# A private accumulator bank and a late output step in the attention loops, against a rotating bank and an output step one pair earlier

## The chip, the cores and the metric

The kernel runs on one core of a Trainium2 chip. The metric is the device time of one execution in microseconds (us). The core's engines each work through a queue of their own in program order and are tied together by semaphores: TensorE (PE, with its weight loads shown apart as PEld), VectorE (DVE), ScalarE (ACT), GpSimd (POOL) and SyncE (SP, which here only issues DMAs).

## The reference, cut to what matters

The program is a stack of transformer layers on 512 tokens of width 1024. The change touches the attention parts alone, which all compute this for pairs of heads, with different queries, keys, masks and scales:

```
logits = einsum('bqhd,bkhd->bhqk', q, k) * scale        # 512 queries, 512 or 256 keys
logits = where(mask, logits, -inf)                      # none for the memory attention
p      = softmax(logits, axis=-1)
out    = einsum('bhqk,bkhd->bqhd', p, v)
```

Nothing of what is computed changes. The rest of the program (projections, a mixture of experts, two feed-forward layers, norms, one more attention called `diff` with code of its own) is the same text before and after.

## The kernel before, in words

Activations lie transposed in SBUF, feature by token. Matrix products with weights are done in three passes on a split into high and low parts (lines 490 to 492), and make up most of the time. Between them lie seven attention stages that share one set of functions: `mla_att` (4 pairs of heads), `dsa` (4), the memory attention `mem0` (2), `fox` (4), `nsa` (8), `mem1` (2) and `mem2` (2), 26 pairs in all.

One pair goes through these steps. PE makes the scores of both heads in three groups for causal stages (`products_pe`, line 993). DVE takes the row maxima in two batches, adding the mask and writing the scores to SBUF in the causal stages (`max_dve`, line 1078 or 1081), and turns them into negated biases at the end of each batch (line 1083). ACT takes the exponentials with their row sums, in the same two batches of four instructions (`exp_act`, line 1097). PE turns the probabilities, 20 blocks of 128x128 for a causal pair (`turn_pe`, line 1010). ACT and DVE copy the turned blocks out of PSUM, ACT the packs 0 and 2 of each head and DVE pack 1 (`turned_copy`, lines 1054 and 1056). PE multiplies them with the values, both heads in turn for each block of keys (`values_products_pe`, line 1029), and spreads the reciprocal row sums, which DVE has made (`sums_dve`, lines 1107 and 1109), over a bank (`sums_spread_pe`, line 1040). ACT copies that bank (line 1198), and DVE multiplies the product by it (line 1210): this is the output step of the pair.

The loops are a software pipeline written out by hand. PE at step s runs the scores of pair s, then the turning, values and spreading of pair s-1. `K.second` gives all stages but `mla_att` a second set of probability buffers, so that pair s may be written while pair s-1 is still being turned; in `mla_att` PE turns first and makes the next scores after that. At step s, ACT runs the output copy of pair s-2, the turned copies of pair s-1 (both heads) and the exponentials of pair s. DVE runs the first batch of maxima of pair s, the output product of pair s-2, the second batch, the turned copies of pair s-1 and the reciprocal sums of pair s-1. `me.tick` lets a side job run at that place: the top-k selection during `mla_att`, and the compressed branch during `nsa`, which has work for PE, ACT and DVE.

PSUM has eight banks. Seven rotate through a pool, `ps`: `take` gives the bank that was given back first and waits for what was named when it was given back. The eighth, `K.ACC` (line 341), holds the product with the values of every pair, so `values_products_pe` waits for the output step of the pair before. `ta` and `td` are pools of four and two SBUF tiles.

Of the kernel before, what the change touches and what calls it, by code (L numbers as in the profile page):

```python
# [11 lines left out]
F32R = mybir.dt.float32r  # L12
I32 = mybir.dt.int32
ACT = mybir.ActivationFunctionType
AX = mybir.AxisListType.X

T = 512
NQ = 4
D = 1024
DC = 8  # L20
# [266 lines left out]
class Kernel:  # L287

    def __init__(self, nc, ctx, dram):
# [3 lines left out]
        def sb(name, shape, dt=F32):  # L293
            return ctx.enter_context(nc.sbuf_tensor(name, shape, dt))
# [2 lines left out]
        with ExitStack() as own:  # L297
            self.hh = own.enter_context(nc.sbuf_tensor("hh", [128, DC, T], F32R))
        self.S_h = sb("S_h", [128, DC, T])
        with ExitStack() as own:  # L300
            self.hl = own.enter_context(nc.sbuf_tensor("hl", [128, DC, T], F32R))
        self.S_l = sb("S_l", [128, DC, T])
        self.raw = sb("raw", [128, RAW, 1024])
        self.wh = sb("wh", [128, HALVES, 1024], F32R)
        self.wl = sb("wl", [128, HALVES, 1024], F32R)
# [652 lines left out]
def pack_of(it, j):  # L958
    return [(p, c0) for p, pack in enumerate(packs(it)) for j_, _, c0 in pack if j_ == j][0]
# [55 lines left out]

def values_products_pe(K, me, a, p, pair):
    it = pair[0]
    bank = K.ACC
    if p:
        me.wait_ge("out", a, p - 1)  # L1020
    for h in range(2):
        for k in pair[h]["v_tok"]:
            me.wait_ge(*k)
    for j in range(it["nkey"]):
        i0 = j if it["causal"] else 0
        pk, c0 = pack_of(it, j)
        for h in range(2):
            me.wait_ge("PT", a, p, h, pk)
            mm = me.e.matmul(bank[64 * h:64 * h + 64, 128 * i0:T], pair[h]["v"](j),  # L1029
                             turned_at(K, a, it, p, h, pk)[:, c0:c0 + T - 128 * i0], start=j == 0, stop=j == it["nkey"] - 1)  # L1030
    mm.then_inc(*me.done("pv", a, p))


def sums_spread_pe(K, me, a, p):
# [52 lines left out]
def exp_act(K, me, a, p, it, b, first):  # L1087
    s = K.st_d("sd", a, p)
    for h in range(2):
        for i in batches(it)[b]:  # L1090
            w = it["width"](i)
            g, c = score_at(it, i)
            dst, n = probs(K, a, p, h, i)[:, 0:w], 4 * h + i
            me.wait_ge("nm", a, p, b)
            for k in buffer_free(K, a, it, p, h, first):
                me.wait_ge(*k)
            me.e.activation(dst, dst if it["mask"] else K.bank("S", a, p, h, g)[:, c], ACT.Exp, bias=s[:, 8 + n:9 + n],  # L1097
                            scale=it["scale"], accum_out=s[:, 16 + n:17 + n]).then_inc(*me.done("exp", a, p, h, i))
# [30 lines left out]
def pt_free(a, p, first):  # L1129
    return [("pv", a, p - 1)] if p >= 1 else list(first)  # L1130
# [19 lines left out]

def attention_act(K, me, a, items, first=(), pt_first=(), ticks=0):
    pairs = pairs_of(items)
    for step in range(len(pairs) + 2):
        p = step - 1
        if step > 1:
            scales_act(K, me, a, p - 1, pairs[p - 1][0])
        me.tick(ticks)
        if 0 <= p < len(pairs):
            for h in range(2):
                turned_copy(K, me, a, p, pairs[p][0], h, pt_free(a, p, pt_first))  # L1160
        for b in range(2):
            if step < len(pairs):
                exp_act(K, me, a, step, pairs[step][0], b, first)
        me.tick(ticks)
    me.alias("end", "act", a)


def attention_dve(K, me, a, items, first=(), pt_first=(), ticks=0):
    pairs = pairs_of(items)
    for step in range(len(pairs) + 2):  # L1170
        p = step - 1
        if step < len(pairs):
            me.take("sd", "sd", a, step)
        if 0 <= p < len(pairs) and not K.second[a]:
            for h in range(2):
                turned_copy(K, me, a, p, pairs[p][0], h, pt_free(a, p, pt_first))
        if step < len(pairs):
            max_dve(K, me, a, step, pairs[step][0], 0, first)
        if step > 1:
            out_dve(K, me, a, p - 1, pairs[p - 1][0])  # L1180
        if step < len(pairs):
            max_dve(K, me, a, step, pairs[step][0], 1, first)
        me.tick(ticks)
        if 0 <= p < len(pairs):
            if K.second[a]:
                for h in range(2):
                    turned_copy(K, me, a, p, pairs[p][0], h, pt_free(a, p, pt_first))
            sums_dve(K, me, a, p, pairs[p])
        me.tick(ticks)
    me.alias("end", "dve", a)  # L1190


def scales_act(K, me, a, p, it):
    if not it["add"]:
        for k in it["war"]:
            me.wait_ge(*k)
    me.wait_ge("rb", a, p)
    me.e.activation(whole_at(K, it), K.bank("rb", a, p), ACT.Copy).then_inc(*me.done("rbs", a, p))


def whole_at(K, it):

    return (K.S_l if it["add"] else K.O)[:, it["c"], :]


def out_dve(K, me, a, p, it):
    u = whole_at(K, it)
    me.wait_ge("rbs", a, p)
    me.wait_ge("pv", a, p)
    me.e.tensor_tensor(u, K.ACC, u, ALU.mult).then_inc(*me.done("out", a, p))  # L1210
    if it["add"]:
        add_out(K, me, ("added", a, p), it["c"], u, ("out", a, p))


def add_out(K, me, key, c, bank, ready):
# [2385 lines left out]
```

## Time and profile before

| | before |
|---|---|
| median of 3 runs | 2670.16 us (2668.06 to 2671.27) |
| the profiled execution's own time | 2668.06 us |
| its span in the profile | 2666.3 us |
| PE busy | 2362.9 us, 89% |
| DVE busy | 1290.3 us, 48% |
| ACT busy | 1070.6 us, 40% |
| POOL busy | 683.4 us, 26% |

The span is the time between the first and the last instruction that the profiler saw. A share of busy time is a mean over the whole program; inside the attention stages it is different, which the view of the stretches shows. PEclk is the clock that was granted to TensorE as a share of its full 2.4 GHz, so 0.50 is 1.2 GHz.

### The profile page before, as it was taken

What the parts mean: (1) busy time and instruction counts of PE and PEld (TensorE: products, weight loads), DVE (VectorE), ACT (ScalarE), POOL (GpSimd) and SP (SyncE); (2) the same over time, 40 slices, a digit from 0 to 9 for tenths busy, and PEclk for the clock granted to TensorE, in tenths of its full rate; (3) what the DMA queues carried; (4) which work ended last, traced back from release to release, by engine and by line L of the source; (5) the groups of instructions that cost most, each with busy time, mean ns of one, the idle gap of its engine ahead of it and who ended that gap; (6) DMA issues with size and microseconds to landing.
All of it is one profiled execution on the core that took longest, in us unless ns stands there. A gap on an engine that the chain in (4) does not pass through costs nothing.

```text
span 2666.3 us, 31087 instructions
## 1 busy us (share of the span) xinstructions
PE 2362.9 (89%) x11372; PEld 1863.9 (70%) x11372; DVE 1290.3 (48%) x2286; ACT 1070.6 (40%) x1888; POOL 683.4 (26%) x419
## 2 busy tenths in 40 slices
PE   5788889998899979989968999998986678999997
PEld 4551568886688767766757888886764566788886
DVE  3667553445699834345544433323336554434233
ACT  3222563435588825235334332222125533333221
POOL 2225122230000022410323332323620141333232
PEclk9799999988799989998978999998997788899998
DMA  4100002312699931120211222221210011222221
GB/s 179 48 24 16 32 26 98 111 64 95 248 397 385 362 107 56 63 83 6 72 48 48 92 98 95 95 103 48 86 64 1 32 64 48 68 99 93 97 95 56
DMA packets 71942, 260.11 MB, mean 98 GB/s; under 512 B 7984, under 2 KB 8112, under 8 KB 71408
## 3 DMA queue, kind: packets, MB, share of 16 engines
q1 hardware_dynamic: 66960, 239.41, 25.5%
q0 software_dynamic: 2672, 11.30, 1.1%
q10 hardware_dynamic: 2160, 7.42, 0.7%
q8 instruction: 92, 1.51, 0.2%
q14 instruction: 58, 0.48, 0.1%
HBM read 246.54 MB, written 11.56 MB: 97 GB/s over the span
## 4 chain that ended last, share of the span: by engine, by line
PE 72%; DVE 9%; issue 8%; ACT 6%; POOL 3%; DMA 2%; SPq 0%; POOLq 0%; DVEq 0%; ACTq 0%
PE ps L490 14%; PE ps L492 14%; PE ps L491 14%; PE ps L1010 2%; PE ps L544 2%; PE ps L2378 2%; PE ps L2379 2%; PE ps L2380 2%; PE ps L525 2%; PE ps L526 2%; PE ps L527 2%; PE ps L1029 2%; PE ps L993 1%; PE ps L689 1%; ACT Sb L1097 1%
## 5 line engine op out<-in xcount | busy, mean ns | idle before, releaser
L437 POOL TENSOR_TENSOR wl<-raw,wh 128x1024 fp32r<-128x1024 f32 x133 | 321.3, 2416 | 1080.0 <-ACT wh L432 806.8
L432 ACT ACTIVATE wh<-raw 128x1024 fp32r<-128x1024 f32 x316 | 331.1, 1056 | 618.2 <-PE ps L492 581.4
L490 PE MATMUL ps<-hh,wh 128*128 128x512 f32 (+1 forms) x1192 | 479.0, 402 | 5.0 <-DVE wl L437 3.5
L492 PE MATMUL ps<-hh,wl 128*128 128x512 f32 (+1 forms) x1192 | 466.9, 392 | 0.0
L491 PE MATMUL ps<-hl,wh 128*128 128x512 f32 (+1 forms) x1192 | 466.7, 392 | 0.0
L437 DVE TENSOR_TENSOR wl<-raw,wh 128x1024 fp32r<-128x1024 f32 x183 | 246.0, 1350 | 423.0 <-ACT wh L432 416.0
L490 PE MATMUL ps<-act,wh 128*128 128x512 f32 (+1 forms) x752 | 293.2, 390 | 27.1 <-POOL wl L437 15.5
L491 PE MATMUL ps<-act,wh 128*128 128x512 f32 (+1 forms) x752 | 290.4, 386 | 0.0
L492 PE MATMUL ps<-act,wl 128*128 128x512 f32 (+1 forms) x752 | 289.8, 385 | 0.0
L490 PEld LDWEIGHTS ps<-hh,wh 128*128 128x128 f32 (+1 forms) x1192 | 225.5, 189 | 61.0 <-issue 11.6
L491 PEld LDWEIGHTS ps<-hl,wh 128*128 128x128 f32 (+1 forms) x1192 | 225.4, 189 | 51.7 <-issue 5.7
L492 PEld LDWEIGHTS ps<-hh,wl 128*128 128x128 f32 (+1 forms) x1192 | 224.9, 189 | 48.5 <-issue 0.4
L490 PEld LDWEIGHTS ps<-act,wh 128*128 128x128 f32 x752 | 147.5, 196 | 56.9 <-issue 18.8
L492 PEld LDWEIGHTS ps<-act,wl 128*128 128x128 f32 x752 | 147.5, 196 | 27.0
L491 PEld LDWEIGHTS ps<-act,wh 128*128 128x128 f32 x752 | 147.9, 197 | 26.3
L525 PE MATMUL ps<-hh,wh 128*128 128x512 f32 (+1 forms) x184 | 81.3, 442 | 58.2 <-DVE hl L637 25.9
L544 PEld LDWEIGHTS ps<-const,ta 128*128 128x128 f32 x700 | 92.6, 208 | 11.1 <-issue 4.4
L2650 DVE TENSOR_TENSOR ta<-ta,ps 128x512 f32<-128x512 f32 x44 | 30.3, 688 | 138.0 <-ACT ta L2625 138.0
L544 PE MATMUL ps<-const,ta 128*128 128x1 f32 (+1 forms) x700 | 89.4, 258 | 5.3 <-ACT ta L2033 1.6
L706 POOL TENSOR_TENSOR td<-td,tab 128x512 f32<-128x512 f32 (+1 forms) x49 | 63.7, 1299 | 112.9 <-PE ps L689 112.9
L637 DVE SCALAR_TENSOR_TENSOR hl<-xT,small,hh 128x512 fp32r<-128x512 f32 x72 | 68.7, 962 | 43.5 <-ACT hh L629 43.1
L525 PEld LDWEIGHTS ps<-hh,wh 128*128 128x128 f32 (+1 forms) x184 | 38.9, 211 | 68.3 <-issue 59.8
(417 smaller groups left out, 4027.5 us busy)
## 6 DMA issues: line engine op xcount, KB each, us to landing
raw<-d_w SPq DMA_DIRECT2D x278, 512.0 KB, 3.5
raw_x<-d_moe SPq DMA_DIRECT2D x84, 512.0 KB, 6.5
raw<-d_moe SPq DMA_DIRECT2D x84, 512.0 KB, 6.6
d_xs<-Sb POOLq DMA_DIRECT2D x7, 514.0 KB, 6.3
Xb<-d_xs ACTq DMA_DIRECT2D x7, 514.0 KB, 5.1
d_ys<-rows ACTq DMA_DIRECT2D x7, 512.0 KB, 6.6
area<-d_mem POOLq DMA_DIRECT2D x3, 1024.0 KB, 5.1
xT<-d_x SPq DMA_DIRECT2D x8, 256.0 KB, 4.9
```

The costliest lines, as they stand in the source:

```text
L432: me.e.activation(hi, raw, ACT.Copy).then_inc(*me.done("wh", m))
L437: me.e.tensor_tensor(lo, raw, hi.bitcast(F32), ALU.subtract).then_inc(*me.done("wl", m))
L490: me.e.matmul(bank[0:m, 0:n], wh[:, c], hi, start=k == 0, stop=False)
L491: me.e.matmul(bank[0:m, 0:n], wh[:, c], lo, start=False, stop=False)
L492: mm = me.e.matmul(bank[0:m, 0:n], wl[:, c], hi, start=False, stop=last)
L525: me.e.matmul(bank[0:m, :], wh[:, c], hi, start=first, stop=False)
L526: me.e.matmul(bank[0:m, :], wh[:, c], lo, start=False, stop=False)
L527: mm = me.e.matmul(bank[0:m, :], wl[:, c], hi, start=False, stop=last)
L544: mm = me.e.matmul(acc[:, nh * i:nh * i + nh], sq[0:rows, 128 * i:128 * i + 128], rhs, start=first and i == 0, stop=last and i == nt - 1)
L637: me.e.scalar_tensor_tensor(K.hl[:, k, :], K.xT[:, k, :], K.gain(st, k), K.hh[:, k, :].bitcast(F32), ALU.mult, ALU.subtract).then_inc(*me. ...
L706: me.e.tensor_tensor(xn, xn, K.tab[0:rows, tb % 4, :], ALU.mult).then_inc(*me.done("cosine", st, n))
L1010: tp = me.e.transpose(bank[:, c:c + 128], probs(K, a, p, h, i)[:, 128 * j:128 * j + 128], K.ident)
```

## The change: its edits

The accumulator of a pair is no longer the eighth bank but one from the rotating pool, and it is given back on the output step of that pair (`me.give("ps", ("pair", a, p), ("out", a, p))`). The output copy of the spread sums goes to a tile of `ta` instead of to the output's own place, and the product goes to `O`, or to a tile of `td` where it is then added. The loops on ACT and DVE have one step less: the output step of pair s-1 stands at the end of step s, and no longer in step s+1. With it three more things are placed otherwise. On ACT, in stages with a second buffer, the turned copies of head 0 of pair s-1 stand behind the first batch of exponentials of pair s, and those of head 1 behind the second. On DVE nothing stands between the two batches of maxima. And the reciprocal sums of pair s are made in step s itself (`sums_dve(K, me, a, step, ...)`), which waits for all exponentials of pair s. The allocation `hl` and `S_l`, which shared memory, is now `hl` alone.

```diff
 def values_products_pe(K, me, a, p, pair):
-    bank = K.ACC
-    if p:
-        me.wait_ge("out", a, p - 1)
+    bank = K.banks[me.take("ps", "pair", a, p)]
...
     mm.then_inc(*me.done("pv", a, p))
+    me.give("ps", ("pair", a, p), ("out", a, p))
...
 def attention_act(K, me, a, items, first=(), pt_first=(), ticks=0):
-    for step in range(len(pairs) + 2):
+    for step in range(len(pairs) + 1):
         p = step - 1
-        if step > 1:
-            scales_act(K, me, a, p - 1, pairs[p - 1][0])
-        me.tick(ticks)
-        if 0 <= p < len(pairs):
+        if step and not K.second[a]:
             for h in range(2):
                 turned_copy(K, me, a, p, pairs[p][0], h, pt_free(a, p, pt_first))
         for b in range(2):
             if step < len(pairs):
                 exp_act(K, me, a, step, pairs[step][0], b, first)
+            if b:
+                me.tick(ticks)
+            if step and K.second[a]:
+                turned_copy(K, me, a, p, pairs[p][0], b, pt_free(a, p, pt_first))
         me.tick(ticks)
+        if step:
+            i = me.take("ta", "rbs", a, p)
+            me.wait_ge("rb", a, p)
+            me.e.activation(K.ta[:, i, :], K.bank("rb", a, p), ACT.Copy).then_inc(*me.done("rbs", a, p))
+            me.give("ta", ("rbs", a, p), ("out", a, p))
...
 def attention_dve(K, me, a, items, first=(), pt_first=(), ticks=0):
-    for step in range(len(pairs) + 2):
+    for step in range(len(pairs) + 1):
...
         if step < len(pairs):
-            max_dve(K, me, a, step, pairs[step][0], 0, first)
-        if step > 1:
-            out_dve(K, me, a, p - 1, pairs[p - 1][0])
+            for b in range(2):
+                max_dve(K, me, a, step, pairs[step][0], b, first)
+        me.tick(ticks)
+        if step and K.second[a]:
+            for h in range(2):
+                turned_copy(K, me, a, p, pairs[p][0], h, pt_free(a, p, pt_first))
+        me.tick(ticks)
         if step < len(pairs):
-            max_dve(K, me, a, step, pairs[step][0], 1, first)
...
-            sums_dve(K, me, a, p, pairs[p])
-        me.tick(ticks)
+            sums_dve(K, me, a, step, pairs[step])
+        if step:
+            out_dve(K, me, a, p, pairs[p][0])
```

The instructions of PE, POOL and SP stand in the same order before and after; only banks differ. On ACT the order changes in the stages with a second buffer. These are ScalarE's instructions of one step of `dsa` before, the third one; L1054 is a turned copy out of PSUM (`ps`), L1097 an exponential, and the second set of probabilities lies in `area`:

```order
L1054 ACTIVATE PT<-ps 128x512
L1054 ACTIVATE PT<-ps 128x384
L1054 ACTIVATE PT<-ps 128x512
L1054 ACTIVATE Sb<-ps 128x384
L1097 ACTIVATE area,stat<-area,stat 128x128
L1097 ACTIVATE area,stat<-area,stat 128x384
L1097 ACTIVATE area,stat<-area,stat 128x128
L1097 ACTIVATE area,stat<-area,stat 128x384
L1097 ACTIVATE area,stat<-area,stat 128x256
L1097 ACTIVATE area,stat<-area,stat 128x512
L1097 ACTIVATE area,stat<-area,stat 128x256
L1097 ACTIVATE area,stat<-area,stat 128x512
```

The same step after the change, where L1094 is the exponential, L1051 the turned copy and L1166 the output copy; one exponential of the first batch stands ahead of this piece:

```order
L1094 ACTIVATE area,stat<-area,stat 128x384
L1094 ACTIVATE area,stat<-area,stat 128x128
L1094 ACTIVATE area,stat<-area,stat 128x384
L1051 ACTIVATE PT<-ps 128x512
L1051 ACTIVATE PT<-ps 128x384
L1094 ACTIVATE area,stat<-area,stat 128x256
L1094 ACTIVATE area,stat<-area,stat 128x512
L1094 ACTIVATE area,stat<-area,stat 128x256
L1094 ACTIVATE area,stat<-area,stat 128x512
L1051 ACTIVATE PT<-ps 128x512
L1051 ACTIVATE Sb<-ps 128x384
L1166 ACTIVATE ta<-ps 128x512
```

The four copies stood ahead of all eight exponentials; now two stand in the middle of them and two behind. The second place is on VectorE, where step 1 of `dsa` passes into step 2. Before, L1107 and L1109 are the reciprocal sums of pair 0, L1078 a maximum with its read of the accumulator, L1083 the bias, L1210 the output product of pair 0:

```order
L1107 TENSOR_SCALAR stat<-stat 128x8
L1109 RECIPROCAL stat<-stat 128x8
L1078 ISA Sb,stat<-ps,const 128x128
L1078 ISA stat 128x1
L1078 ISA Sb,stat<-ps,sel 128x384
L1078 ISA stat 128x1
L1078 ISA Sb,stat<-ps,const 128x128
L1078 ISA stat 128x1
L1078 ISA Sb,stat<-ps,sel 128x384
L1078 ISA stat 128x1
L1083 TENSOR_SCALAR stat<-stat 128x4
L1210 TENSOR_TENSOR O<-ps,O 128x512
```

After, at the same place (L1053 is the turned copy, L1104 and L1106 the reciprocal sums, now of pair 1, and L1207 the output product of pair 0):

```order
L1053 COPY PT<-ps 128x384
L1053 COPY Sb<-ps 128x384
L1104 TENSOR_SCALAR stat<-stat 128x8
L1106 RECIPROCAL stat<-stat 128x8
L1207 TENSOR_TENSOR O<-ps,ta 128x512
L1075 ISA Sb,stat<-ps,const 128x128
L1075 ISA stat 128x1
L1075 ISA Sb,stat<-ps,sel 128x384
L1075 ISA stat 128x1
L1075 ISA Sb,stat<-ps,const 128x128
```

The output product now stands ahead of the first batch of maxima of pair 2 instead of between its two batches.

## Rows read from the trace of the kernel before

**Rows 1.** The page, part 1: busy time of the engines.
```profile
PE 2362.9 (89%) x11372; PEld 1863.9 (70%) x11372; DVE 1290.3 (48%) x2286; ACT 1070.6 (40%) x1888; POOL 683.4 (26%) x419
```

**Rows 2.** Stretches of `dsa`, `fox`, `nsa`: length, busy PE, PEld, DVE, ACT, POOL, PEclk.
```profile
344.00:386.00 42.00, 36.24 (x282) 25.85 (x283) 22.75 (x93) 30.52 (x88) 0.00 (x0) 0.96 0.01 1
1036.00:1080.00 44.00, 41.89 (x346) 30.95 (x345) 23.85 (x95) 29.64 (x86) 3.75 (x3) 1.00 0.00 1
1150.00:1272.00 122.00, 103.34 (x764) 78.72 (x766) 66.88 (x244) 62.76 (x179) 2.37 (x1) 0.89 0.15 48
```

**Rows 3.** What PE sat idle for before line 1010, and before line 1029: us, times.
```profile
  ACT Sb L1097: 42.3, 25
...
  DVE O L1210: 2.1, 2
```

**Rows 4.** Timeline of `dsa`, one whole step: start, us, engine, line, operation, [idle before].
```profile
356.80 0.39 ACT L1097 ACTIVATE area<-area,stat 128x128 f32<-128x128 f32 x1
...
358.51 1.04 PE L1040 MATMUL ps<-const,stat 128*64 128x128 f32 x16
...
358.76 0.50 ACT L1097 ACTIVATE area<-area,stat 128x256 f32<-128x256 f32 x1
...
360.76 0.29 DVE L1078 CUSTOM_DVE_ANT_0 Sb<-ps,const 128x128 f32<-128x128 f32 x1 [4.04 <-PE ps L993]
...
361.15 0.58 ACT L1198 ACTIVATE O<-ps 128x512 f32<-128x512 f32 x1
...
362.34 0.69 DVE L1210 TENSOR_TENSOR O<-ps,O 128x512 f32<-128x512 f32 x1
362.54 1.15 ACT L1054 ACTIVATE PT<-ps 128x512 f32<-128x512 f32 x2 [0.81 <-PE ps L1010]
...
365.19 1.40 PE L1029 MATMUL ps<-PT,area 128*64 128x512 f32 x5
...
365.29 0.49 ACT L1054 ACTIVATE area<-ps 128x384 f32<-128x384 f32 x1 [0.58 <-PE ps L1010]
...
367.39 1.11 PE L1040 MATMUL ps<-const,stat 128*64 128x128 f32 x16
```

**Rows 5.** Timeline of `dsa`: the turning of the first pair and of the last.
```profile
352.33 4.04 PE L1010 MATMUL ps<-const,Sb 128*128 128x128 f32 x20 [2.42 <-ACT Sb L1097]
...
379.12 2.37 PE L1010 MATMUL ps<-const,area 128*128 128x128 f32 x20 [1.77 <-ACT area L1097]
```

**Rows 6.** Timeline of `fox`: the first turning, then one step.
```profile
1045.78 2.38 PE L1010 MATMUL ps<-const,Sb 128*128 128x128 f32 x20 [0.36 <-ACT Sb L1097]
...
1050.29 1.14 PE L1040 MATMUL ps<-const,stat 128*64 128x128 f32 x16
...
1053.40 0.29 DVE L1078 CUSTOM_DVE_ANT_0 Sb<-ps,const 128x128 f32<-128x128 f32 x1 [4.56 <-PE ps L993]
...
1060.42 1.14 PE L1040 MATMUL ps<-const,stat 128*64 128x128 f32 x16
```

**Rows 7.** Timeline of `mem0`.
```profile
612.29 0.47 ACT L1097 ACTIVATE Sb<-ps,stat 128x256 f32<-128x256 f32 x1 [1.70 <-DVE stat L1083]
...
613.87 1.42 DVE L1081 TENSOR_REDUCE stat<-ps 128x1 f32<-128x256 f32 x4
...
615.46 0.51 ACT L1097 ACTIVATE Sb<-ps,stat 128x256 f32<-128x256 f32 x1
...
619.88 1.94 PE L1029 MATMUL ps<-PT,sel 128*64 128x512 f32 x8
...
621.65 1.04 PE L1040 MATMUL ps<-const,stat 128*64 128x128 f32 x16
```

**Rows 8.** Timeline of `nsa`: first maximum of pair 1, spreading of pair 0.
```profile
1156.35 0.29 DVE L1078 CUSTOM_DVE_ANT_0 S_h<-ps,const 128x128 f32<-128x128 f32 x1
...
1162.81 1.14 PE L1040 MATMUL ps<-const,stat 128*64 128x128 f32 x16
```

**Rows 9.** A stretch inside the turning at 352.33 us, columns as in rows 2.
```profile
353.00:354.00 1.00, 1.00 (x7) 1.00 (x6) 0.47 (x4) 0.60 (x1) 0.00 (x0) 0.50 0.00 0
```

More of the change, by code:

```diff
@@ L299, in __init__ @@
         self.S_h = sb("S_h", [128, DC, T])
-        with ExitStack() as own:
-            self.hl = own.enter_context(nc.sbuf_tensor("hl", [128, DC, T], F32R))
-        self.S_l = sb("S_l", [128, DC, T])
+        self.hl = sb("hl", [128, DC, T], F32R)
         self.raw = sb("raw", [128, RAW, 1024])
@@ L1173, in attention_dve @@
             me.take("sd", "sd", a, step)
-        if 0 <= p < len(pairs) and not K.second[a]:
+        if step and not K.second[a]:
             for h in range(2):
@@ L1177, in attention_dve @@
         if step < len(pairs):
-            max_dve(K, me, a, step, pairs[step][0], 0, first)
-        if step > 1:
-            out_dve(K, me, a, p - 1, pairs[p - 1][0])
-        if step < len(pairs):
-            max_dve(K, me, a, step, pairs[step][0], 1, first)
-        me.tick(ticks)
[L1184 to L1187, printed above, removed]
-            sums_dve(K, me, a, p, pairs[p])
-        me.tick(ticks)
-    me.alias("end", "dve", a)
[L1193 to L1203, printed above, removed]
+            for b in range(2):
[5 more added lines that the diff above has]
+        me.tick(ticks)
+        if step < len(pairs):
+            sums_dve(K, me, a, step, pairs[step])
+        if step:
+            out_dve(K, me, a, p, pairs[p][0])
+    me.alias("end", "dve", a)
 def out_dve(K, me, a, p, it):
-    u = whole_at(K, it)
+    c = it["c"]
     me.wait_ge("rbs", a, p)
     me.wait_ge("pv", a, p)
-    me.e.tensor_tensor(u, K.ACC, u, ALU.mult).then_inc(*me.done("out", a, p))
     if it["add"]:
-        add_out(K, me, ("added", a, p), it["c"], u, ("out", a, p))
+        i = me.take("td", "part", a, p)
+        me.e.tensor_tensor(K.td[:, i, :], K.bank("pair", a, p), K.tan("rbs", a, p), ALU.mult).then_inc(*me.done("out", a, p))
+        me.give("td", ("part", a, p), ("added", a, p))
+        add_out(K, me, ("added", a, p), c, K.td[:, i, :], ("out", a, p))
+        return
+    for k in it["war"]:
+        me.wait_ge(*k)
+    me.e.tensor_tensor(K.O[:, c, :], K.bank("pair", a, p), K.tan("rbs", a, p), ALU.mult).then_inc(*me.done("out", a, p))
 def add_out(K, me, key, c, bank, ready):
```

## The prediction

> **What bounds the kernel now.** I read the page first: PE is busy for 89% of the span, DVE for 48%, ACT for 40% [rows 1], so over the whole program a microsecond of DVE or ACT costs nothing unless PE waits for it. Next I read the stretches of the attention stages, since the edit lies only there. PE is busy for 36.2 of 42 us in `dsa`, 41.9 of 44 in `fox` and 103.3 of 122 in `nsa` [rows 2]. These stages are close to PE's own work, but with little to spare. Third come PE's waits: before the turned blocks it sat idle for 42.3 us on ACT's exponentials, in 25 waits, and before the values only 2.1 us on the output product, in 2 waits [rows 3]. So the accumulator bank that is made free costs next to nothing today, and what PE waits for is ACT. Last I read one step of `dsa` as a timeline, to see who is just in time: the spreading ends at 358.51 + 1.04 = 359.55 and the next at 367.39 + 1.11 = 368.50, a period of 8.95 us. In it the exponentials of pair 2 run from 356.80 to 361.15 on ACT while PE multiplies the values, the copies of turned blocks at 362.54 come as soon as PE has turned, and the values start at 365.19, when the copy of head 1 has just passed [rows 4]. Exponentials and copies lie beside PE's work because ACT has no exponential of the next pair ahead of the copies.
>
> **The change, causal stages with a second buffer (`dsa`, `fox`, `nsa`).** PE's instructions are the same and in the same order. On ACT the copies of head 0 go behind the first four exponentials of the next pair, those of head 1 behind all eight. The values need the first pack of head 1 before their second matmul, so they now wait for the whole chain maxima, exponentials, copies. On DVE, the output product (0.69) goes ahead of the maxima, and the reciprocal sums of pair s, which wait for the last exponential of pair s, go ahead of the maxima of pair s+1. With t as the end of one spreading, a step of `dsa` after the change is:
>
> ACT copies the spread sums (0.58) and DVE multiplies (0.69), with two hand-overs of some 0.03: t+1.3. The scores for the first maximum are there at 360.76 - 359.55 = 1.2, so the maxima start at t+1.3. The first batch with its bias takes 1.67, from 360.76 to some 0.1 past the output product's start at 362.34: t+3.0. First exponentials 358.76 - 356.80 = 1.96: t+5.0. Two copies of head 0, 0.6 and 0.5: t+6.1. Second exponentials 361.15 - 358.76 = 2.39: t+8.5 (their biases are ready before: the second batch stands between the output product's end at 363.03 and the values at 365.19, so it takes 2.2 at most: t+5.2). First copy of head 1, 0.6: t+9.1. From the start of the values at 365.19 to the end of spreading at 368.50 are 3.31, which PE spends mostly on what needs both heads: t+12.4. So the period goes from 8.95 to 12.4, plus 3.45 [rows 4]. PE's scores and turned blocks lie under it.
>
> First step: before, PE starts turning pair 0 at 352.33 as its last exponential ends, while DVE is already at the maxima of pair 1. Now the maxima of pair 1 wait for the reciprocal sums, hence for that exponential. From about 352.0, 0.4 for the sums, then 1.67, 1.96, 1.1, 2.39, 0.6 and 3.25 to the end of spreading: 363.5 against 359.55, plus 3.95 [rows 4, 5]. Last step: there are no more exponentials, they were done during the wait, so the idle 1.77 before turning goes: minus 1.75 [rows 5]. `dsa` has one first, two middle and one last step: 3.95 + 2 x 3.45 - 1.75 = **+9.1**.
>
> `fox` has twice the products for its scores, so the first maximum comes 1053.40 - 1051.43 = 2.0 after the spreading instead of 1.3. By the same chain, t+13.2 against a period of 10.13 (1051.43 to 1061.56): plus 3.1. First step from 1045.5: 0.4, 1.67, 1.96, 1.1, 2.39, 0.6, 3.35 give 1057.0 against 1051.43, plus 5.55 [rows 4, 6]. The last step I take as in `dsa`. 5.55 + 6.2 - 1.75 = **+10.0**.
>
> `nsa`, eight pairs. First step: maxima of pair 1 start at 1156.35, now 0.7 later for the sums and two gate products (four small instructions). 1157.05 + 1.67 + 1.96 + 1.1 + 2.39 + 0.6 + 3.3 = 1168.1 against the spreading's end at 1163.95: plus 4.1 [rows 4, 8]. In the next six steps PE has work of the compressed branch between the scores and the turning or after the spreading, which can cover the longer chain; but copies and output step also stand behind that branch's waits on ACT and DVE. Bounds: 0 (all covered) and 3.45 (none, as in `dsa`). I take 2.0 each, a little above the middle, because PE is idle 18.7 of the 122 us as it is [rows 2]. The last step gains nothing, as PE has branch work there. 4.1 + 12 = **+16.1**, bounds 4 and 25.
>
> **The memory attention (three stages of two pairs).** Exponentials are 0.46 apart here ((615.46 - 612.29) / 7). Pair 0's end at 615.97. The maxima of pair 1 stood at 613.87; now they follow the sums. 615.97 + 0.4 + 1.42 + 0.17 + four exponentials 1.84 + copy 0.6 + four exponentials 1.84 + copy 0.6 = 622.85 for the values of head 1, which were started at 619.88. So plus 3.0; three times **+9.0** [rows 7]. Bounds 2 and 3.5 each.
>
> **`mla_att`, banks, memory.** Without a second buffer ACT's order stays. The output product leaves the gap between the maxima, and the wait for the accumulator (2.1 us in 2 waits over all stages [rows 3]) goes: **-1.0**, bounds -2.1 and 0. The rotating bank now makes PE wait, before the last group of scores, for the output product of the pair before; that is done at t+1.3, and in `dsa` PE comes to that group at about t+1.4. If it were late by the whole product, 0.7 a step, it would still lie under the ACT chain. The larger hold on `ta` and `td`, and `S_l`, cost nothing: no other user works in these loops.
>
> **The clock.** Before the turned blocks at 352.33 PE was idle 2.42 us, and the granted clock in them was 0.50, that is 1.2 GHz; they took 4.04 [rows 5, 9]. At 379.12, after 1.77 us idle, the same 20 took 2.37 [rows 5]. In my new step PE has turned everything by t+5.3, has one block of values (0.9) for head 0, and then sits until t+9.1, some 2.6 us. A step caught at 1.2 GHz then costs 4.04 - 2.37 = 1.7 more. There are 13 such steps (3, 3 and 7): bounds 0 and 22. I take one in five, as the pause is broken by a block and near the shorter row: **+4.4**.
>
> The Trainium skill ("TensorE: Matmul & The Clock Gate", section "HAM oscillation — how this bites in real kernels") says that when a kernel waits between its matmul bursts in every tile, the clock is throttled again in every tile and each burst starts cold. By that rule all 13 steps would pay; it is the third rival below.
>
> **The sum** against the profiled execution's own 2668.06 us: -1.0 + 9.1 + 10.0 + 16.1 + 9.0 + 4.4 = +47.6, so **2716 us**. The median of the runs shown is 2.1 us above that execution, which is inside the spread of 3.2 us between runs.
>
> **Rivals.** (1) The order on ACT does not decide, and the shorter maxima do: faster. For it: PE's wait of 42.3 us for exponentials [rows 3] would shrink, as they start earlier. Its place is the copy of head 1; it decides if that copy is done when PE has turned its block, at about t+5.3, and my chain puts it at t+9.1. Its price would be -1.0, two last steps of -1.75 and some 0.4 in each of nine other steps, -8: 2660. (2) The branch work of `nsa` covers its middle steps and the first steps are cheaper than I add up: 47.6 - 12 - 4.4 - some 4 = +27, 2695. For it: PE has 103 us of work in 122 there. Against: the same chain of ACT and DVE carries the branch. (3) The clock: every lengthened step falls to 1.2 GHz, as in rows 5 at 2.42 us idle. 43.2 + 22 = +65, 2733. Against: one block breaks the pause. (4) The change does nothing, since these stages make up only some 300 of 2666 us and ACT is at 40%: 2668. Against: ACT in `dsa` is busy 30.5 of 42 us [rows 2].
>
> **How the numbers follow.** Forecast (2703 to 2727) 0.56; rival 2 0.18; rival 3 0.20; rival 1 0.04; no difference 0.02. What a measurement of this kernel can tell from no change is about 0.2%, 5.3 us. Slower is then 0.56 + 0.18 + 0.20 = 0.94, same 0.02, faster 0.04. The range takes in rival 2's figure and rival 3's: 2692 to 2738, leaving about 0.08 below and 0.09 above.
>
> **What would show it right or wrong.** In the profile of the changed kernel: the period from spreading to spreading in `dsa` at 12 to 13 us (wrong if below 10) and in `fox` at 13; PE idle before line 1025 with ACT's copy as releaser, about 3 us for each of some 16 steps; the idle before line 1008 for exponentials much smaller than 42 us; first maximum of pair 1 behind the last exponential of pair 0 at each stage's start. The clock term is wrong if PEclk in `dsa` stays at 0.96 or falls under 0.85. If `nsa` grows by less than 8 us or more than 25, its middle steps were mis-sized. Stages outside attention should keep their lengths to within a microsecond or two.

## The result, and the profile after

| | median | runs | ratio to before, 95% interval |
|---|---|---|---|
| before | 2669.83 us | 2668.06 to 2671.27 (4) | 1 |
| after | 2732.88 us | 2727.05 to 2735.51 (4) | 1.0229 (1.0206 to 1.0252) |

The kernel became slower by 63 us. The profiled execution took 2733.07 us, with a span of 2731.3 us against 2666.3, so 65.0 us are to be found in the trace. The forecast was 2716 (2692 to 2738): right side, right range, 16.9 us too low. The third rival, the clock, had 2733.

The page's first part answers to [rows 1]:

```profile
PE 2394.7 (88%) x11372; PEld 1872.0 (69%) x11372; DVE 1292.4 (47%) x2286; ACT 1067.9 (39%) x1888; POOL 682.4 (25%) x419
```

The count of PE's instructions is the same. DVE and ACT do the same work in a longer span, and PE is busy for longer although it was given nothing more to do: a first hint of a slower clock, though not a measure of it (see `fox` below). The stretches of `dsa`, `fox` and `nsa` answer to [rows 2] (the columns are the same):

```profile
346.00:402.00 56.00, 45.04 (x283) 29.02 (x284) 23.15 (x94) 30.15 (x88) 0.00 (x0) 0.88 0.00 1
1060.00:1113.00 53.00, 45.76 (x345) 30.68 (x344) 24.21 (x95) 29.03 (x86) 3.73 (x3) 1.00 0.00 1
1173.00:1331.00 158.00, 120.20 (x813) 85.87 (x811) 73.33 (x259) 64.25 (x184) 2.34 (x1) 0.88 0.11 37
```

In `dsa` PE is busy for 45.0 us instead of 36.2, at a granted clock of 0.88. In `fox` the clock stayed at 1.00 in this execution, and PE's busy time grew from 41.9 to 45.8 all the same, so not all of the longer busy time is the clock.

What PE sat idle for before the turned blocks (now line 1008), and then before the values (now line 1025), answers to [rows 3]:

```profile
  ACT Sb L1094: 40.5, 25
  DVE stat L1075: 10.0, 22
  ACT area L3007: 7.5, 4
...
  ACT PT L1051: 58.1, 35
  issue: 26.2, 92
  DVE area L2892: 13.5, 2
```

The waits of the values for ACT's copies grew from 4.3 to 58.1 us. The numbers of this view add up the idle time of PE's matmuls and that of its weight loads; of the 58.1 us the matmuls alone have 23.4, in 18 waits, and of the 42.3 us of [rows 3] 18.3, in 12. That is the new wait. The old wait, 42.3 us before the turned blocks in `Sb`, is nearly all still there (40.5). With the exponentials in the other tiles taken in, it went from 51.3 to 41.3.

One middle step of `dsa` as a timeline, to be laid beside [rows 4]. The spreading of pair 0 ended at 365.92 + 1.25 = 367.17:

```profile
367.27 0.60 ACT L1166 ACTIVATE ta<-ps 128x512 f32<-128x512 f32 x1 [4.71 <-PE ps L1037]
367.90 0.69 DVE L1207 TENSOR_TENSOR O<-ps,ta 128x512 f32<-128x512 f32 x1 [5.65 <-ACT ta L1166]
368.50 0.28 DVE L1075 CUSTOM_DVE_ANT_0 Sb<-ps,const 128x128 f32<-128x128 f32 x1
...
370.20 0.41 ACT L1094 ACTIVATE Sb<-Sb,stat 128x128 f32<-128x128 f32 x1 [2.33 <-DVE stat L1080]
...
372.19 0.94 ACT L1051 ACTIVATE PT<-ps 128x512 f32<-128x512 f32 x2
372.90 1.04 PE L1025 MATMUL ps<-PT,area 128*64 128x512 f32 x2 [0.52 <-ACT PT L1051]
...
375.43 0.57 ACT L1051 ACTIVATE PT<-ps 128x512 f32<-128x512 f32 x1
...
376.05 1.64 PE L1025 MATMUL ps<-PT,area 128*64 128x512 f32 x5 [2.11 <-ACT PT L1051]
...
379.87 1.12 PE L1037 MATMUL ps<-const,stat 128*64 128x128 f32 x13
```

Maxima at t+1.3, exponentials at t+3.0, copies of head 0 at t+5.0, values of head 1 at t+8.9 (9.1 was forecast): the chain is there link by link. What is not as forecast is its tail. From 376.05 to the end of the spreading at 380.99 are 4.94 us, where the same work took 3.31 before. The stretches say why:

```profile
374.00:376.00 2.00, 0.00 (x0) 0.00 (x0) 0.17 (x1) 2.00 (x8) 0.00 (x0) 1.00 0.00 0
376.00:377.00 1.00, 0.95 (x4) 0.61 (x6) 0.20 (x1) 0.37 (x1) 0.00 (x0) 0.72 0.02 8
377.00:378.00 1.00, 1.00 (x6) 0.55 (x4) 0.00 (x0) 0.00 (x0) 0.00 (x0) 0.50 0.00 0
```

PE stands still from 373.94 to 376.05 while ACT makes the second exponentials; then the granted clock falls to 0.50, that is 1.2 GHz, just as PE gets its operands.

Read from the timelines, from the first turned block of a stage to the end of its last spreading, and the steps within:

| stage | before | after | change | forecast (without clock) |
|---|---|---|---|---|
| `dsa` | 32.44: 7.22, 8.95, 8.84, 7.43 | 45.89: 12.65, 13.82, 13.81, 5.61 | +13.45 | +9.1 |
| three memory stages | 11.45 each: 6.5, 4.96 | 17.04, 16.46, 16.96 | +16.1 | +9.0 |
| `fox` | 33.30: 5.65, 10.13, 10.12, 7.40 | 42.21: 10.96, 12.76, 12.88, 5.61 | +8.9 | +10.0 |
| `nsa` | 112.78: 6.67, 17.81, 22.94, 14.51, 20.48, 10.57, 11.35, 8.45 | 139.97: 11.57, 19.58, 29.57, 14.03, 24.94, 14.92, 16.80, 8.56 | +27.2 | +16.1 |
| `mla_att` | 40.05 | 40.04 | 0 | -1.0 |
| sum | | | +65.7 | +43.2 |

Everything outside these stages together makes -0.7 of the 65.0. That is a net figure: single stretches between the stages went from +2.2 us (from `dsa` to `mem0`) to -4.2 (from `mem2` to the end). This last stretch, which no edit touches, took between 417.6 and 421.9 us over all the traces, so differences of this size come without an edit there. The loss is in the steps; two questions stay: which of the parts makes it, and what the clock costs.

### The profile page after: what moved, and what is told of

Read it like the earlier page. It is cut to its first block, busy times and chain, and to the rows that moved or that the text cites. A ratio compares the mean times of both kernels' runs of the same rounds, so it can differ in the third digit from the quotient of the medians.

```text
span 2731.3 us, 31098 instructions
## 1 busy us (share of the span) xinstructions
PE 2394.7 (88%) x11372; PEld 1872.0 (69%) x11372; DVE 1292.4 (47%) x2286; ACT 1067.9 (39%) x1888; POOL 682.4 (25%) x419
## 3 DMA queue, kind: packets, MB, share of 16 engines
q10 hardware_dynamic: 2160, 7.42, 0.7%
## 4 chain that ended last, share of the span: by engine, by line
PE 70%; DVE 9%; ACT 8%; issue 8%; POOL 3%; DMA 2%; SPq 0%; POOLq 0%; DVEq 0%; ACTq 0%
PE ps L488 14%; PE ps L490 14%; PE ps L489 14%; PE ps L1025 2%; PE ps L542 2%; ACT Sb L1094 2%; PE ps L2373 2%; PE ps L2374 2%; PE ps L2375 2%; PE ps L523 2%; PE ps L524 2%; PE ps L525 2%; PE ps L687 1%; PE ps L991 1%; PE ps L1008 1%
## 5 line engine op out<-in xcount | busy, mean ns | idle before, releaser
L488 PEld LDWEIGHTS ps<-hh,wh 128*128 128x128 f32 (+1 forms) x1192 | 225.2, 189 | 60.8 <-issue 11.8
L627 ACT ACTIVATE hh<-xT,small 128x512 fp32r<-128x512 f32 x72 | 51.7, 718 | 86.3 <-POOL xT L1899 32.0
```

The source lines that it names most:

```text
L488: me.e.matmul(bank[0:m, 0:n], wh[:, c], hi, start=k == 0, stop=False)
```

## The experiments

Each ratio is to the kernel before, timed on the same chip, with its 95% interval. A stage's length is taken as in the table above, from one execution. That execution can lie up to some 11 us from the median of its kernel (2713.89 against 2703.16 in the run with copies between), so the ratios tell the whole and the stages tell the place.

### Which part of the change

**Copies first again.** The kernel after, with ACT's copies back ahead of all exponentials:

```diff
-        if step and not K.second[a]:
+        me.tick(ticks)
+        if step:
             for h in range(2):
                 turned_copy(K, me, a, p, pairs[p][0], h, pt_free(a, p, pt_first))
         for b in range(2):
             if step < len(pairs):
                 exp_act(K, me, a, step, pairs[step][0], b, first)
-            if b:
-                me.tick(ticks)
-            if step and K.second[a]:
-                turned_copy(K, me, a, p, pairs[p][0], b, pt_free(a, p, pt_first))
```

> The changed kernel with one thing put back: on ScalarE all turned copies of pair s-1 stand ahead of the exponentials of pair s, as before. Theory (the place of the copies on ScalarE makes the loss in every step, and the idle that it leaves drops the clock): dsa goes from a period of 13.8 us back to 9 or 9.3, the clock of dsa back to about 0.96, and the total to 2671 to 2682, since only the sums ahead of the maxima and the rotating bank are left. Rival A (the rotating bank and the early output step hold PE back): stays at 2715 to 2733. Rival B (the reciprocal sums ahead of the next maxima make most of it): 2710 to 2725.

Measured: 2684.61 us, ratio 1.0069 (1.0051 to 1.0086). `dsa` took 35.31 us (7.85, 10.05, 9.99, 7.42). Of the 2.3% some 1.6 are gone. The rest was a little more than the theory had: 2684.61 for at most 2682, and middle steps near 10.0 for at most 9.3.

**Copies between, alone.** The kernel before, with only ACT's order changed as in the kernel after:

```diff
-        me.tick(ticks)
-        if 0 <= p < len(pairs):
+        if 0 <= p < len(pairs) and not K.second[a]:
...
                 exp_act(K, me, a, step, pairs[step][0], b, first)
+            if b:
+                me.tick(ticks)
+            if 0 <= p < len(pairs) and K.second[a]:
+                turned_copy(K, me, a, p, pairs[p][0], b, pt_free(a, p, pt_first))
```

> The kernel before with one thing changed: on ScalarE the turned copies of pair s-1 stand between and behind the two batches of exponentials of pair s. Accumulator, output step and sums stay as before. Theory: middle steps of dsa at 13.5 to 13.9 us, as in the changed kernel, and only the first step of each stage is shorter than there by some 2 us, as the maxima of pair 1 do not wait for the exponentials of pair 0: 2715 to 2725. Rival A (rotating bank): 2670 to 2675. Rival B (sums ahead of the maxima): below 2690.

Measured: 2703.16 us, ratio 1.0133 (1.0116 to 1.0150). `dsa`: 8.74, 13.68, 13.60, 5.61. In `dsa` ACT's order alone makes nearly the whole of the longer middle steps, but of the first step's +5.4 us only 1.5. The time missed the theory's 2715 to 2725 by 12 us, on the low side: the first steps of the memory stages, 7.3 us, are nearly as short as before (6.5), not only some 2 us shorter than after the change.

**Sums late again.** The kernel after, with the reciprocal sums of pair s-1 behind the copies, as before:

```diff
+        if step:
+            sums_dve(K, me, a, p, pairs[p])
         me.tick(ticks)
-        if step < len(pairs):
-            sums_dve(K, me, a, step, pairs[step])
```

> The changed kernel with the reciprocal sums of pair s-1, not of pair s, made at step s on VectorE, behind the turned copies, so that no maximum waits for the exponentials of its own stage's last pair. Theory: only the first step of each of the six stages with a second buffer gets shorter, by 2 us or some more where the clock then stays up: 2713 to 2722; middle steps of dsa stay at 13.8. Rival B: below 2700, middle steps under 12. Rival A: no change, 2728 to 2735.

Measured: 2709.12 us, ratio 1.0156 (1.0139 to 1.0173). `dsa`: 8.73, 13.81, 13.81, 5.61; memory stages 12.29 each instead of 16.5 to 17.0. The theory's middle steps are there, but the sums were worth more than it had (2713 to 2722). The first steps show what the early sums do. In the kernel after, at the start of `dsa`:

```profile
354.41 0.17 DVE L1104 TENSOR_SCALAR stat<-stat 128x8 f32<-128x8 f32 x1 [2.67 <-ACT Sb L1094]
354.52 0.63 PE L1008 MATMUL ps<-const,Sb 128*128 128x128 f32 x4 [2.42 <-ACT Sb L1094]
354.61 0.20 DVE L1106 RECIPROCAL stat<-stat 128x8 f32<-128x8 f32 x1
354.73 0.24 DVE L1075 CUSTOM_DVE_ANT_0 area<-ps,const 128x128 f32<-128x128 f32 x1
```

DVE stands idle for 2.67 us until ACT's last exponential of pair 0, and only then begins the maxima of pair 1. With copies ahead of the exponentials this delay is nearly covered (7.85 against 7.22); with copies behind them it sets the end (12.65 against 8.74; 1.7 of this is half clock, as the filler below shows). So the two order changes do not add: the sums cost 0.7% in the one order (1.0229 against 1.0156), and in the other 0.16% (1.0069 against 1.0053, below), which the intervals don't tell from nothing.

**The private bank.** The kernel after, with K.ACC and its wait again:

```diff
-    bank = K.banks[me.take("ps", "pair", a, p)]
+    bank = K.ACC
+    if p:
+        me.wait_ge("out", a, p - 1)
...
-    me.give("ps", ("pair", a, p), ("out", a, p))
```

> The kernel after the change, but the pair accumulator is the one private bank again instead of a bank of the rotating pool. Theory (the bank is not what costs or gives): the values of a pair start some 9 us after the spreading, and the output product that frees the private bank ends some 1.3 us after it, so the wait is hidden; same as after, 2728 to 2737 us, first dsa step 12.7 and middle steps 13.8 us. Rival (the rotating bank makes PE wait ahead of the last scores, and so delays the maxima): each of the 13 steps gets 0.5 to 0.7 us shorter and the kernel comes to 2720 to 2726.

Measured: 2725.02 us, ratio 1.0221 (1.0195 to 1.0247), beside 1.0229; `dsa` 45.89 us, to the hundredth the same. The time lies in the rival's range, but the steps of `dsa` did not get shorter, and the ratios can't be told apart. In the whole, then, the bank's price in this order is not seen. One stage shows it: `nsa` took 135.95 us instead of 139.97, and its fifth step 21.00 instead of 24.95. At the start of that step PE waits for an output product with the rotating bank, and does not with the private one:

```profile
1265.74 2.43 PE L991 MATMUL ps<-area 64*128 64x128 f32 x16 [1.59 <-DVE O L1207]
```

The other kernels agree: that step takes 23.7 to 24.95 us in all seven with the rotating bank and 20.5 to 21.6 in all six with the private one, whatever the order. Part of the difference between these two kernels, 1.7 us, is half clock.

**Copies first and sums late.** Both edits together, which leaves the rotating bank and the earlier output step:

> Both order changes undone: ACT's copies of turned blocks ahead of all exponentials, the reciprocal sums of a pair one step late behind the copies; what stays of the change is the rotating bank and the output step that moved one step forward. Theory (ACT's order and the early sums are all of the loss, and they don't add): 2664 to 2674 us, dsa steps within 0.5 us of 7.2, 8.95, 8.84 and 7.43. Rival (the output product ahead of the next maxima costs by itself, since DVE waits for ACT's copy of the spread sums before it may begin them): dsa and fox steps 0.7 to 1.2 us longer as in the run with copies first alone, 2676 to 2683.

Measured: ratio 1.0053 (1.0036 to 1.0070), `dsa` 7.18, 9.55, 9.88, 7.42. The theory missed: half a per cent stays. The time is the rival's, but the next run gives it another cause. In this run the waits before the scores (line 991) are

```profile
  DVE O L1204: 21.5, 13
  issue: 7.9, 33
  DVE td L1198: 7.0, 4
```

and in the timeline of `dsa`, whose last column shows the wait:

```profile
357.92 0.58 ACT L1163 ACTIVATE ta<-ps 128x512 f32<-128x512 f32 x1
358.53 0.69 DVE L1204 TENSOR_TENSOR O<-ps,ta 128x512 f32<-128x512 f32 x1 [5.12 <-ACT ta L1163]
359.14 0.28 DVE L1075 CUSTOM_DVE_ANT_0 Sb<-ps,const 128x128 f32<-128x128 f32 x1
359.28 1.13 PE L991 MATMUL ps<-area 64*128 64x512 f32 x4 [1.06 <-DVE O L1204]
```

The output product frees the accumulator. ACT's copy for it stands behind all exponentials of the step. A rotating pool hands the bank on to the scores of the next pair, so PE waits for the output product there, where a private bank made it wait only before the values.

**The private bank in that kernel.** The same edit as above, on the kernel with copies first and sums late:

> The run with copies first and sums late, and the private accumulator bank again; of the change only the output step that moved one step forward stays. In that run PE waited 12.2 us ahead of the scores for output products (9.2 and 3.0), which stand behind ACT's exponentials: the rotating bank had moved the wait for an output product from the values to the scores. Theory (that wait is what was left of the loss): with the private bank it goes, dsa middle steps back from 9.5 and 9.9 to 8.8 to 9.0, nsa up to 5 us shorter; 2664 to 2672 us. Rival (the early output product ahead of the next maxima costs by itself): dsa steps stay above 9.4, 2676 to 2682.

Measured: ratio 1.0001 (0.9986 to 1.0016). The memory stages (11.45) and `fox` (33.29) are back to the hundredth, `nsa` 115.4 instead of 120.1; before the scores no output product is waited for, only ACT's copies of the spread sums, as in the kernel before (there 6.3 and 1.6 us by the same view):

```profile
  ACT ta L1164: 8.5, 8
  issue: 7.3, 31
  DVE area L831: 6.9, 4
```

So where nothing hides it the rotating bank costs about 0.5%. The middle steps of `dsa` (9.34 and 9.88 against 8.95 and 8.84) are above the theory's 8.8 to 9.0: together 1.4 us more than in the kernel before, with the early output step and ACT's copy for it behind the exponentials as all that is left. In the whole time it isn't seen.

### What the clock costs

**Two idle-time matmul groups.** The kernel after, with work that nothing uses put into PE's pause:

```diff
+            if j == 0 and h == 1 and K.second[a] and p < FILLED[a if isinstance(a, str) else a[0]]:
+                for _ in range(2):
+                    me.e.matmul(K.ACC, K.ident, K.cs("tri"), start=True, stop=True)
             mm = me.e.matmul(bank[64 * h:64 * h + 64, 128 * i0:T], pair[h]["v"](j),
```

> The changed kernel with two matmuls of 128x512 into the idle eighth bank between the first product of head 0 and that of head 1, in the lengthened steps: 17 steps, work that nothing uses. At full clock they take 1.7 us of a wait of 2.1 in dsa. Theory (1.2 GHz in the values of dsa and of the memory stages is 1.6 to 2.5 us a step, because PE sat idle before them): the granted clock in the values of dsa is 1.00, its period falls from 13.8 to 12.2, the memory stages lose 2 us each, total 2715 to 2725. Rival (the clock does not follow from that pause, or the slow values have another cause): the filler adds its own time where it does not fit, 2733 to 2745.

Measured: 2736.92 us, ratio 1.0259 (1.0242 to 1.0276): no gain. But the stages differ. `dsa` became 5.1 us shorter (10.96, 12.13, 12.12, 5.61: 1.7 us in each of three steps); behind the first turned blocks its granted clock was 1.00:

```profile
362.00:408.00 46.00, 44.33 (x278) 29.38 (x276) 22.23 (x58) 25.03 (x65) 9.20 (x6) 1.00 0.02 7
```

`fox` stayed (42.42), the memory stages took 16.8, 18.2 and 18.2, `nsa` 151.8. The filler's own rows show the reason, in `dsa`, in `nsa` and in a memory stage:

```profile
385.85 1.98 PE L1029 MATMUL ps<-const 128*128 128x512 f32 x4
...
1240.44 3.78 PE L1029 MATMUL ps<-const 128*128 128x512 f32 x4
...
1468.87 3.78 PE L1029 MATMUL ps<-const 128*128 128x512 f32 x4
```

Begun at the full clock it takes 2.0 us and fits the pause; begun at half it takes 3.8 and pushes the values back. The values behind it are quick in either case: 1472.58 to 1475.75, where the kernel after took 1461.20 to 1466.01.

**One group.** The same with `range(1)`, and none in `fox`:

> The kernel after the change with one matmul group of 128x512 elements that nothing uses (1 us at the full clock, 2 us at half), put between the values block of head 0 and the rest of the values, in every step but the last of dsa, nsa and the three memory stages. With two such groups the values behind them took 3.2 us instead of 4.9, but where the clock was at half already when they began, they took 3.8 us and pushed the values back. Theory (the half clock in the values is a loss of its own, 1.4 to 2.6 us a step, beside the longer chain): with one group, which is never longer than PE's wait, dsa middle steps go from 13.8 to 12.1, the first from 12.65 to 11.0, and mem and nsa do not lose as they did with two; 2716 to 2728 us. Rival (one group does not keep the clock, or the time at full clock is given back elsewhere): within 4 us of 2733 or above it.

Measured: ratio 1.0238 (1.0211 to 1.0265), so again no gain in the whole, against the theory's figure. `dsa` 40.81 and the memory stages 15.9 each are shorter, by 5.1 and 2.8 us in all; `fox`, which has no filler here, took 43.87, one step of it at half clock. In `nsa` the values of head 1 after the pause took 3.24 us instead of 4.93 in the first step, 1.7 less; but in steps 3, 6 and 7 it was 2.5, 2.7 and 1.6 us longer. There the copy of head 1 is already done when PE gets its first block, there is no pause, and the filler lies on the path. So the two runs show the price of the clock in a step of `dsa`, and that filler of a fixed size does not win it back in the whole.

### A version that beats both?

ACT is busy for 7.1 of the 8.95 us of a `dsa` step, more than DVE (5.5), so I moved its copy of the spread sums to DVE, in three kernels. The edit, here in the kernel before:

```diff
-            scales_act(K, me, a, p - 1, pairs[p - 1][0])
...
+        if step > 1:
+            scales_dve(K, me, a, p - 1, pairs[p - 1][0])
         if step < len(pairs):
             max_dve(K, me, a, step, pairs[step][0], 0, first)
```

With copies first and sums late, rotating bank:

> The same as the run with copies first and sums late, but the copy of the spread sums out of PSUM (0.58 us) is made by DVE instead of ACT, just ahead of the output product. Theory (in the old order a step of dsa is ACT's own work: 8 us of exponentials and copies plus this copy, period 8.9): middle steps of dsa and fox 0.4 to 0.6 us shorter, nsa up to 3 us shorter, 2658 to 2668 us, perhaps a version that beats both kernels. Rival (DVE's copy stands ahead of the next maxima and takes 0.69 us there, so the exponentials come later by as much as ACT gains): steps as before or longer, 2668 to 2680.

Measured: 2676.58 us, ratio 1.0032 (1.0015 to 1.0049), `dsa` 7.18, 8.61, 8.50, 7.42: the middle steps are shorter by more than the theory had and below the kernel before, the whole time is the rival's.

The same with the private bank:

> The run before this one with the copy of the spread sums on DVE instead of ACT. With the rotating bank that copy's move made a dsa middle step 1.2 us shorter (9.7 to 8.55). Theory: ACT's own work is the bound of a dsa step, so it stays near 8.5 with the private bank too, fox 10.1 as in the kernel before; 2660 to 2668 us, at or just below the kernel before. Rival (DVE's copy and product ahead of the maxima cost what ACT gains): 2668 to 2676.

Measured: 2669.73 us, ratio 1.0001 (0.9989 to 1.0013), `dsa` 31.70, `fox` 33.29: the steps as expected, the whole time no better than the kernel before.

And the kernel before with this one edit:

> The kernel before, with one edit: the copy of the spread sums is made by DVE ahead of the first maxima instead of by ACT ahead of the copies of turned blocks. Theory (ACT bounds the step): 0.3 to 0.6 us less in each of the 13 middle steps where PE waits for exponentials, 2660 to 2666 us. Rival: DVE's 0.69 us ahead of the maxima put the exponentials back by as much, 2666 to 2674.

Measured: 2674.94 us, ratio 1.0015 (1.0001 to 1.0029). `dsa` hardly gained (32.32). `mla_att`, where DVE makes copies of turned blocks ahead of its maxima, became 3.7 us longer (43.75), and `nsa` 5.3 (118.1), nearly all of it in its third step. I take the first for the rival's mechanism, in a place that it didn't name; the second is not explained. None of the three beats the kernel before.

## Why the prediction was right or wrong, point by point

**The chain on ACT: right.** Values of head 1 at t+8.9 in `dsa` for t+9.1. In `mem0` the prediction has ACT's last copy at 622.85; after the stage's shift of 17.85 us it ended at 640.70, which is the same. Putting the old order back took most of the loss away, and the new order alone brought most of it. The period of `dsa`, 13.8, lies above the 12 to 13 that the prediction named, by the clock: at full clock it is 12.1. Rival 1 (faster) and rival 4 (nothing) fall with it.

**First steps: right but for the clock.** Forecast 3.95, 5.55, 4.1 and 3.0 for `dsa`, `fox`, `nsa` and memory; measured 5.4, 5.3, 4.9 and 5.0 to 5.6 (the terms for `dsa` add up to 363.4 and not 363.5, so to 3.8). Without the lengthened values (1.7, 0, 1.7 and about 2.4 each, below) they would be 3.7, 5.3, 3.2 and 3.0. The run with late sums confirms that the sums ahead of the maxima are what makes most of it in `dsa` and memory. In `nsa` it is not: there the first step is 11.55 with the sums late too, against 6.67 before. In `fox` it is 10.42, but 1.7 of that are half clock, which this step had in that run and not in the kernel after; at full clock the early sums make some 2.2 of its 5.3.

**The clock term: mis-sized, the largest error.** The sum had 4.4 us, one in five of 13 steps at 1.7. The price per step was right: 1.7 us came back in each `dsa` step when PE was kept busy. PEclk in `dsa`, 0.88, fell between the prediction's two marks, 0.96 and 0.85, and so said neither. The count was wrong twice. All three `dsa` steps paid, 5.1 us. And the memory stages, which I had left out of the count, paid most: their chain gives +3.0, they grew by 5.6, 5.0 and 5.5, because turning ends early and PE then crawls through the values:

```profile
640.76 2.82 PE L1025 MATMUL ps<-PT,sel 128*64 128x512 f32 x5 [0.98 <-ACT PT L1051]
...
644.00:646.00 2.00, 2.00 (x13) 1.51 (x11) 0.00 (x0) 0.00 (x0) 0.00 (x0) 0.50 0.01 4
```

That is 16.1 - 9.0 = 7.1 us. In `nsa` the values of four steps took 4.93, 5.55, 5.02 and 5.28 us, and in the kernel before 3.34, 5.18, 3.35 and 3.34: some 5.8 us more with the pauses apart (1.7, 0.4, 1.7 and 2.0). This last is my reading of the timelines; no run isolates it. `fox` paid nothing in this trace. Together about 18 us instead of 4.4, which is 13.6 of the 16.9 that were missing. An estimate by another way comes near: PE's busy time times the share of the clock that was not granted, summed over the stages, is 15.5 us before and 34.7 after, 19.2 more. By it `dsa` has 5.1, the memory stages 9.0, `nsa` 4.1, `mla_att` 1.2 and `fox` nothing. The count is that of one execution. Thirteen executions of this kernel took 2722.5 to 2741.2 us, the shortest at a mean granted clock of 0.920 and the longest at 0.913.

**Rival 3 hit the time, not quite the places.** It had 13 steps including `fox` and excluding memory, 22 us on top of 43.2. Measured are about 18 on top of 47.7, so that its 2733 came out so close is in part luck. The Trainium skill ("TensorE: Matmul & The Clock Gate", section "HAM oscillation — how this bites in real kernels") has each burst start cold where every tile waits. The waits of the page's own case are for DMAs and longer than the 2 us here, so its rule was stretched to all 13 steps. In the kernel after, `dsa` and the memory stages do as it says, at 0.50, and `fox`, with nearly the same waits, does not, at 1.00; in other runs single steps of `fox` do (last section). The prediction named that rule as its third rival and discounted it with the argument that one block breaks the pause. That argument was the fault: in `dsa` the block of head 0 did break the pause, and the clock fell anyway.

**Middle steps of `nsa`: too small.** Six at 2.0 is 12; the six grew by 1.8, 6.6, -0.5, 4.5, 4.3 and 5.5, that is 22.2, of which the clock is some 4. The whole stage grew by 27.2, beyond the 25 that the prediction had set as the sign of mis-sized middle steps. They were taken as half covered, though the branch work between hangs on the same ACT and DVE. One row shows it, a wait of PE before the values for DVE's branch work:

```profile
1243.89 3.38 PE L1025 MATMUL ps<-PT,area 128*64 128x512 f32 x7 [6.61 <-DVE area L2892]
```

The mean is 3.7 (3.0 without the clock) beside the stated bound of 3.45; single steps went well beyond it. One term was left out of `nsa` altogether: the wait for the rotating bank, next but one. How the rest splits over the steps is open; the third step took 22.9 to 29.6 us over the traces without filler, and 28.3 of them with one copy moved in the kernel before.

**Middle steps of `fox`: +2.7 for 3.1; last steps: -1.8 for -1.75.** Sizes right; in `fox` the values of head 1 started 9.5 us after the spreading (1089.80, the spreading ended at 1080.28), where the chain had 9.9.

**`mla_att` and the bank: not -1.0 but 0.** The accumulator's wait before the values went (2.1 us [rows 3], of which the matmuls have 0.9), and the stage's last step became 1.05 us shorter, as forecast. Its first step took it back through the clock: 12.70 us for 11.53, at a granted clock of 0.77 for 0.85, with PE busy throughout. With the private bank it was 11.53 again, also at 0.85. Before the scores (line 991) PE now sat idle for output products, 15.7 and 3.3 us by the same view (7.9 for the matmuls alone); 0.7 of that is in `dsa`, the rest in `nsa`. The prediction had said that this wait would lie under ACT's chain. In `dsa` it does: the private bank changed nothing there. In `nsa` it does not: the private bank took some 4 us away. The same edit with copies first shows what the bank costs in the whole where the cover is gone, 0.5%. The prediction had put it at nothing.

**The old wait for exponentials: wrong.** "Much smaller than 42 us" came out at 40.5. I took all of it as waits inside the changed loops, and as PE's own, where the matmuls have 18.3 of it. Asked by stage, before and after: `mla_att` 13.6 and 13.0, each memory stage 6.6 to 7.2 and 5.9 to 7.0. These stages carry most of it, and their first pairs have nothing to put ahead. Only `dsa` (10.9 to 5.6) and `fox` (5.2 to 3.1), with all their tiles counted, gave some back.

## What to carry to other kernels

Work that a just-in-time consumer waits for must not be queued behind work that has a step of slack, however idle that engine is over the whole program. When a step is lengthened by a wait of PE, price the matmuls behind the wait at half clock as well, as the dear bound, in every stage that has the wait, short ones included. A buffer that is moved from a private place to a rotating pool does not lose its wait; ask who is given it next, and whether that one is nearer to the start of the chain.

## What the runs showed of the hardware

Equal pauses, unequal clocks. Three rows of the kernel after: in `fox`, and two in `nsa`, all with the same matmuls of head 1 as at 376.05 in `dsa` (1.64 us, behind a pause of 2.11), and behind a pause of 2.1 to 2.2 us.

```profile
1077.04 1.08 PE L1025 MATMUL ps<-PT,area 128*64 128x512 f32 x5 [2.11 <-ACT PT L1051]
...
1195.36 1.75 PE L1025 MATMUL ps<-PT,area 128*64 128x512 f32 x5 [2.17 <-ACT PT L1051]
...
1285.17 1.08 PE L1025 MATMUL ps<-PT,area 128*64 128x512 f32 x5 [2.18 <-ACT PT L1051]
```

So the length of the pause just ahead does not decide alone. Nor does the stage. These are the values of head 1 in the third step of `fox`, with the granted clock behind them, in the kernel after and then with the private bank, where PE has the same instructions in the same order and the same pause here:

```profile
1102.68 1.08 PE L1025 MATMUL ps<-PT,area 128*64 128x512 f32 x5 [1.78 <-ACT PT L1051]
...
1103.00:1105.00 2.00, 2.00 (x21) 1.42 (x19) 0.00 (x0) 0.00 (x0) 0.00 (x0) 1.00 0.00 0
...
1092.98 1.52 PE L1027 MATMUL ps<-PT,area 128*64 128x512 f32 x5 [1.78 <-ACT PT L1052]
...
1094.00:1096.00 2.00, 2.00 (x12) 1.08 (x9) 0.00 (x0) 0.00 (x0) 0.00 (x0) 0.50 0.00 0
```

The step took 12.88 us in the one and 14.57 in the other. It took 14.57 with copies between and with one group of filler too, and 12.88 with the sums late. What decides between the two is not shown. With one group of filler in the pause, `dsa` kept the full clock, although a pause of 1.05 us stayed:

```profile
369.99 1.08 PE L1031 MATMUL ps<-PT,area 128*64 128x512 f32 x5 [1.05 <-ACT PT L1057]
```
